# Decode pages at four rows to a partition, a page on 32 partitions, in a one-core decoder step kernel

## The chip, the cores and the metric

The kernel runs on one core of a Trainium2 chip. The metric is the device time of one execution in microseconds; lower is better.

## What is computed

One inference step of a two-layer trunk, for a prompt of 1024 rows and for 8 sample sequences of 8 new rows each. Each layer projects, runs three mixers side by side (retention, stick-breaking attention "sb", forgetting attention "fox"), gates and projects back. The sample sequences also attend to 4096 cached positions each, held in 32 pages of 128 rows; a row of a page is 5 heads of 64 float32 values. The part that matters here, cut:

```python
# stick-breaking, over 4096 cached + 8 new positions
z = einsum('bthd,bshd->bhts', q, k) * scale
ln1m = where(mask, log_sigmoid(-z), 0.0)
rc = lax.cumsum(ln1m, axis=3, reverse=True)
excl = concatenate([rc[..., 1:], zeros_like(rc[..., :1])], -1)
a = where(mask, exp(log_sigmoid(z) + excl), 0.0)
out = einsum('bhts,bshd->bthd', a, v)
# forgetting attention
s = einsum('bthd,bshd->bhts', q, k) * scale + c_q - c_k   # c = cumsum of log forget values
out = softmax(where(mask, s, -inf)) @ v
```

The first needs, for each position, a sum over all later positions; the second needs a running sum of one value per position and head.

## The kernel before

The program is written by hand, engine by engine; semaphores order the engines, and each engine does its work in the order of its own code. A layer runs eight phases: projections, retention, prompt attention and decode for sb, and the same for fox. The decode phase runs twice per layer, so four times in all. It is `decode(phase, L)` on TensorE, ScalarE and VectorE.

**Data.** For each of the 8 sequences, 32 key pages and 32 value pages are loaded in groups of 8 (`PG8`), 4 groups each. Keys go into `ringK` (two groups; one half lies in the buffer W, one in `branch`), from SyncE (`load_k`, L553); 4 of the 8 pages of the first sequence's groups come from ScalarE (`bring_keys`). Values go into `ringV` (two groups) from GpSimd (`load_values`, L730). Every page is one DMA whose 128 rows lie on 128 partitions. A key group is loaded once TensorE has turned the group that its buffer held (`kt_ready`); a value group once TensorE has used that buffer's group (`v_used`). The last two value groups come from SyncE through `ringK`.

**TensorE, for a sequence `b`** (`sequence`): it turns 20 blocks of keys (`turn_blocks`, four 128x128 transposes each, L1117), multiplies by the queries (`score`, L1139), turns the scores (`turn_rows`, L1153) so that a position is a partition and a page is a column, and between these weighs the values of the sequence before (`weigh`, L1202, 80 small matmuls a group). ScalarE and VectorE take the turned blocks out of PSUM (L1548, L2069), two banks deep.

**The sums.** For sb, VectorE computes `soft` and scans it over the 33 slots of each of 40 rows (32 pages and the new rows; `later`, L2107). `fold` on TensorE (L1169, L1170) then adds over the partitions: six matmuls of 440 columns into three PSUM banks, and VectorE adds them to `zs` (`exponents`, L2119). For fox, `page_sum` is scanned within each page, TensorE turns it (`turn_forget`, L1100: ten 128x128 transposes) and VectorE copies it to `forget` (`turned_forget`, L2012). `Steps`, called `link`, makes VectorE wait for the instruction it has just issued.

```python
sp.dma_start(ringK[g % 2][:, p * DA:(p + 1) * DA],
             cache[L, bass.ds(pg, 1)].rearrange("a s h d -> s (a h d)"))\
    .then_inc(s[f"k{g % 2}"], 16)
```

Of the kernel before, what the change touches and what calls it, by code (L numbers as in the profile page):

```python
# [28 lines left out]
P = 128  # L29
# [12 lines left out]
PAGES = 32  # L42
# [5 lines left out]
GROUPS = PAGES // PG8  # L48
HI = HA * NEW
# [84 lines left out]
def tables():  # L134
# [17 lines left out]
    t["later_page"] = (j // PAGES == i // PAGES) & (j > i)  # L152
# [47 lines left out]
DECODE_STEPS = {"sb": 3, "fox": 5}  # L200
# [33 lines left out]
def step_program(nc, x_prompt, x_sample, state_ret, cache_sb_k, cache_sb_v, cache_fox_k,  # L234
# [10 lines left out]
    with ExitStack() as ctx:  # L245
# [210 lines left out]
        forget_turned = sem("forget_turned")  # L456
        forget_ready = sem("forget_ready")
# [51 lines left out]

        def page_numbers(engine, at, n):  # L510

            span = pages[0:1, at:at + n] if isinstance(at, int) else pages[0:1, bass.ds(at, n)]
            return nc.values_load_multi_w_load_instructions(span, engines=[engine])[1]
# [8 lines left out]
        def _(sp):  # L522
# [3 lines left out]
            sp.dma_start(page_rows[:], page_table.rearrange("(a b) p -> (b p) a", a=2),  # L526
                         allow_slow_non_contiguous=True).then_inc(rows_in, 16)
# [18 lines left out]
            def load_k(L, kind, b, g, pages_of_group=PG8):  # L546
# [5 lines left out]
                for p, pg in enumerate(page_numbers(mybir.EngineType.SP, b * PAGES + g * PG8, pages_of_group)):  # L552
                    sp.dma_start(ringK[g % 2][:, p * DA:(p + 1) * DA],  # L553
                                 cache[L, bass.ds(pg, 1)].rearrange("a s h d -> s (a h d)"))\
                        .then_inc(s[f"k{g % 2}"], 16)

            def decode_loads(L, kind):
# [14 lines left out]
                for g in range(2, GROUPS):  # L572
                    sp.wait_ge(s["kt_ready"], (SEQS - 1) * BLOCKS + 5 * (g + 1))
                    for p, pg in enumerate(page_numbers(mybir.EngineType.SP, (SEQS - 1) * PAGES + g * PG8, PG8)):
                        sp.dma_start(ringK[g % 2][:, p * DA:(p + 1) * DA],
                                     CACHE[kind][1][L, bass.ds(pg, 1)].rearrange("a s h d -> s (a h d)"))\
# [71 lines left out]
        def _(pool):  # L648
# [17 lines left out]
            pool.wait_ge(rows_in, 16)  # L666
            pool.sem_inc(rows_next, 1)
            with pool.Fori(0, DEPTH) as L:
# [54 lines left out]
                def load_values(kind):  # L723

                    cache = CACHE[kind][1]
                    def load_group(b, g):

                        await_dma(dec[kind]["v_used"], b * GROUPS + g + 1)
                        for p, pg in enumerate(page_numbers(mybir.EngineType.Pool, b * PAGES + g * PG8, PG8)):
                            pool.dma_start(ringV[:, g % 2, p * DA:(p + 1) * DA],  # L730
                                           cache[L, bass.ds(pg, 1)].rearrange("a s h d -> s (a h d)"))\
# [64 lines left out]
        def _(pe):  # L796
# [271 lines left out]
            def decode(phase, L):  # L1068
# [24 lines left out]
                def turn_forget():  # L1093

                    for h in range(HA):
                        pe.wait_ge(forget_part, 2)
                        if h >= 2:
                            pe.wait_ge(forget_ready, h - 1)
                        for half in range(2):
                            ins = pe.transpose(ps[:, 6 + h % 2, half * P:(half + 1) * P], page_sum[:, half, h, :],  # L1100
                                               ident)
                        ins.then_inc(forget_turned, 1)

# [17 lines left out]
                def score(b, g):  # L1121
# [11 lines left out]
                    if g == 1 and not is_first(b):  # L1133

                        pe.wait_ge(s["soft_ready"], b)
# [1106 lines left out]
```

## Time and profile before

| | |
|---|---|
| median of 3 runs | 3598.28 us (3588.35 to 3599.67) |
| profiled execution, its own time | 3598.73 us |
| its span | 3597.2 us |
| TensorE busy | 3175.1 us, 88% |
| VectorE, ScalarE, GpSimd busy | 36%, 26%, 20% |
| mean granted TensorE clock | 0.942 |
| data read from HBM | 410.28 MB |

The profile is of one execution. The span is its stretch from the first to the last instruction; 1.5 us lie around it. Busy is the share of the span in which an engine had an instruction of the program under way; the DMA share is that of the core's 16 DMA engines, and can read slightly over 1 in short windows. The four decode phases lie at about 613 to 932, 1193 to 1504, 2398 to 2714 and 2975 to 3283 us.

### The profile page before, as it was taken

How to read it: one execution, taken by the hardware profiler on the slowest of the kernel's cores; microseconds unless marked ns; L12 is line 12 of the kernel's file. 1: busy time of each engine (PE TensorE's matmuls, PEld its weight loads, DVE VectorE, ACT ScalarE, POOL GpSimd, SP SyncE). 2: the span in 40 equal slices, each digit the busy share in tenths (PEclk: the TensorE clock that was granted, in tenths of full speed). 3: DMA queues.
4: the chain of work that ended last, by engine and by line, in shares of the span. 5: the costliest groups of instructions: out<-in, count | busy, mean ns of one | idle time of the engine just before them, and what ended most of it. 6: DMA issues, size and time to landing. Idle time of an engine off the chain costs nothing. (4 is left out here: it accounts for less than half of the span.)

```text
span 3597.2 us, 67796 instructions
## 1 busy us (share of the span) xinstructions
PE 3175.1 (88%) x25256; PEld 1967.1 (55%) x25256; DVE 1310.9 (36%) x2842; ACT 939.9 (26%) x1740; POOL 709.8 (20%) x1250
## 2 busy tenths in 40 slices
PE   6999989888889788799989999988889887877998
PEld 4566655455656455444455566655556554554443
DVE  3225055444324444211241350644443244442221
ACT  2012233333225333111021121434332253331110
POOL 0000033244210144300000000433441102452000
PEclk9999999999999899899999999999999898998999
DMA  5011102788320598610131011028882206994102
GB/s 170 27 35 35 43 18 73 228 286 280 102 75 1 167 296 281 225 57 14 47 98 33 24 43 49 1 95 260 269 289 63 69 1 220 294 308 155 56 30 73
DMA packets 268656, 439.67 MB, mean 122 GB/s; under 512 B 48817, under 2 KB 216402, under 8 KB 268338
## 3 DMA queue, kind: packets, MB, share of 16 engines
q1 hardware_dynamic: 205810, 239.96, 20.9%
q0 software_dynamic: 55744, 189.25, 16.0%
q10 hardware_dynamic: 6912, 7.87, 0.6%
q8 instruction: 126, 2.06, 0.2%
q14 instruction: 64, 0.52, 0.0%
HBM read 410.28 MB, written 26.65 MB: 121 GB/s over the span
## 5 line engine op out<-in xcount | busy, mean ns | idle before, releaser
L854 PE MATMUL ps<-W,xT 128*128 128x320 f32 (+7 forms) x5120 | 1485.9, 464 | 12.2 <-DVEq L470 11.5
L854 PEld LDWEIGHTS ps<-W,xT 128*128 128x128 f32 (+1 forms) x5120 | 853.5, 183 | 579.1 <-issue 288.5
L730 POOL DMA_DIRECT2D branch<-in_cache_fox_v_dram x480 | 258.9, 539 | 588.3 <-issue 546.7
L730 POOL DMA_DIRECT2D branch<-in_cache_sb_v_dram x480 | 258.4, 538 | 375.7 <-issue 334.9
L1117 PE MATMUL ps<-C,W 128*128 128x128 f32 x1280 | 203.1, 304 | 71.3 <-DMA W<-in_cache_fox_k_dram 25.5
L1548 ACT ACTIVATE branch<-ps 128x512 f32<-128x512 f32 x288 | 165.3, 595 | 360.0 <-PE ps L1117 360.0
L995 PE MATMUL ps<-branch 64*128 64x512 f32 (+7 forms) x480 | 207.9, 560 | 51.3 <-POOLq L470 27.6
L1117 PE MATMUL ps<-C,branch 128*128 128x128 f32 x1280 | 193.4, 294 | 66.7 <-DMA branch<-in_cache_fox_k_dram 23.2
L1202 PE MATMUL ps<-branch 128*8 128x64 f32 x9920 | 183.5, 234 | 63.8 <-DMA branch<-in_cache_fox_v_dram 28.6
L1117 PEld LDWEIGHTS ps<-C,W 128*128 128x128 f32 x1280 | 154.2, 153 | 137.1 <-issue 57.7
L1117 PEld LDWEIGHTS ps<-C,branch 128*128 128x128 f32 x1280 | 146.6, 148 | 148.6 <-issue 100.3
L1139 PE MATMUL ps<-branch,work 128*32 128x512 f32 x896 | 226.7, 625 | 0.8
L1202 PEld LDWEIGHTS ps<-branch 128*8 128x8 f32 x9920 | 159.6, 99 | 88.2 <-issue 34.2
L2069 DVE COPY branch<-ps 128x512 f32<-128x512 f32 x160 | 107.8, 688 | 188.9 <-PE ps L1117 188.9
L1556 ACT ACTIVATE work<-ps 128x512 f32<-128x512 f32 x160 | 92.2, 597 | 316.8 <-PE ps L1139 316.8
L683 POOL DMA_DIRECT2D out_dram<-work x32 | 17.7, 552 | 743.1 <-ACT work L1364 549.0
L995 PEld LDWEIGHTS ps<-branch 64*128 64x128 f32 (+1 forms) x480 | 82.6, 203 | 132.2 <-issue 65.5
L1939 DVE TENSOR_TENSOR_SCAN branch<-branch 128x1024 f32<-128x1024 f32 (+7 forms) x80 | 108.9, 1361 | 77.6 <-POOL branch L720 60.9
L1139 PE MATMUL ps<-W,work 128*32 128x512 f32 x384 | 135.3, 648 | 1.6 <-issue 1.6
L1153 PE MATMUL ps<-C,work 128*128 128x128 f32 x640 | 102.3, 293 | 24.2 <-ACT work L1556 24.2
L2084 DVE COPY branch<-ps 128x64 f32<-128x64 f32 x256 | 46.3, 226 | 203.9 <-PE ps L1153 153.0
L1772 DVE TENSOR_TENSOR work<-ps,branch 128x512 f32<-128x512 f32 (+1 forms) x40 | 25.5, 638 | 250.8 <-PE ps L854 250.5
(244 smaller groups left out, 3380.3 us busy)
## 6 DMA issues: line engine op xcount, KB each, us to landing
branch<-in_cache_sb_v_dram POOLq DMA_DIRECT2D x480, 160.0 KB, 4.4
branch<-in_cache_fox_v_dram POOLq DMA_DIRECT2D x480, 160.0 KB, 4.2
W<-in_cache_sb_k_dram SPq DMA_DIRECT2D x248, 160.0 KB, 3.5
W<-in_cache_fox_k_dram SPq DMA_DIRECT2D x248, 160.0 KB
branch<-in_cache_sb_k_dram SPq DMA_DIRECT2D x240, 160.0 KB, 4.5
branch<-in_cache_fox_k_dram SPq DMA_DIRECT2D x240, 160.0 KB, 4.3
W<-in_w_in_dram SPq DMA_DIRECT2D x14, 1280.0 KB, 6.4
W<-in_w_in_dram SPq DMA_DIRECT2D x9, 1536.0 KB, 7.3
```

Source lines behind the costliest of these rows:

```text
L730: pool.dma_start(ringV[:, g % 2, p * DA:(p + 1) * DA], cache[L, bass.ds(pg, 1)].rearrange("a s h d -> s (a h d)"))\
L854: ins = pe.matmul(out, src[:, k, t * P:t * P + R], W[W_OF[seg]][:, k, a:z], start=(k == 0), stop=(k == kc - 1), **place)
L995: ins = pe.matmul(ps[:, 2 * (u % 2) + c // 512, 0:w], qT[q, a, t * P:(t + 1) * P], kT[q, a, c:c + w], start=True, stop=True)
L1117: ins = pe.transpose(ps[:, n % 2, m * P:(m + 1) * P], ringK[g % 2][:, at:at + P], ident)
L1139: ins = pe.matmul(ps[q:q + 32, bank, :], q_now[:, kk, :], kT_d[(5 * g + kk) % SLOTS], start=True, stop=True, tile_position=(0, q), skip_gr ...
L1153: ins = pe.transpose(ps[:, 6 + j % 2, m * P:(m + 1) * P], z_rows[:, 2 if j == 4 else j % 2, m * P:(m + 1) * P], ident)
L1202: ins = pe.matmul(out(h, a), pr[:, h, :, g * PG8 + first + p], values[:, c:c + HD], start=False, stop=False, tile_position=(0, 32 * a), sk ...
L1548: act.activation(kT_d[n % SLOTS], ps[:, n % 2, :], ACT.Copy).then_inc(s["kt_act"], 1)
L1556: act.activation(z_rows[:, 2 if j == 4 else j % 2, :], ps[:, 3 if j == 4 else (5 if j % 2 else 2), :], ACT.Copy)\
L1939: link(dve.tensor_tensor_scan(prod[:, e:SEQ][:, ::-1], r[:, ::-1], r[:, ::-1], 1.0, ALU.mult, ALU.bypass))
L2069: dve.tensor_copy(kT_d[n % SLOTS], ps[:, n % 2, :]).then_inc(s["kt_dve"], 1)
L2084: dve.tensor_copy(by_pair[:, j, 2 * NEW * kk:2 * NEW * (kk + 1), :, 0], src[:, kk, 0:2 * NEW])
```

## The change

A page now lies on 32 partitions, four consecutive rows of 1280 bytes side by side on each: page `p` of a group goes to partitions 32(p mod 4) onward, and four pages fill the columns that four pages filled before. In the score layout a partition now belongs to one of four pages, and its 32 slots are 8 quads: the four slots of a quad are four consecutive positions of a page, and the next quad is four pages further on. For sb the scan over the slots thus sums the later positions of the quad and of the later quads of the same partition, and `fold` adds what the other partitions hold, one value per quad, from every fourth slot. For fox, the per-page sums are turned by VectorE in 32x32 blocks.

```diff
+QUAD = 4
+QUADS = PAGES // QUAD
-    t["later_page"] = (j // PAGES == i // PAGES) & (j > i)
+    page_of = QUAD * (r % QUADS) + r // 32
+    t["later_page"] = (j // QUADS % 4 == i // QUADS % 4) & (page_of[:, None] > page_of[None, :])
-DECODE_STEPS = {"sb": 3, "fox": 5}
+DECODE_STEPS = {"sb": 5, "fox": 5}
+        def page_place(ring, p):
+            return ring[32 * (p % QUAD):32 * (p % QUAD + 1), p // QUAD * QUAD * DA:(p // QUAD + 1) * QUAD * DA]
+        def page_of(cache, L, pg):
+            return cache[L, bass.ds(pg, 1)].rearrange("a (s r) h d -> s (a r h d)", r=QUAD)
-            sp.dma_start(page_rows[:], page_table.rearrange("(a b) p -> (b p) a", a=2),
-                         allow_slow_non_contiguous=True).then_inc(rows_in, 16)
+            by_quad = page_table.rearrange("(x b) (q a) -> a b q x", x=2, a=QUAD)
+            for a in range(QUAD):
+                sp.dma_start(page_rows[32 * a:32 * (a + 1), :], by_quad[a],
+                             allow_slow_non_contiguous=True).then_inc(rows_in, 16)
# load_k; the same edit in the last values (SyncE), bring_keys (ScalarE) and load_values (GpSimd)
-                    sp.dma_start(ringK[g % 2][:, p * DA:(p + 1) * DA],
-                                 cache[L, bass.ds(pg, 1)].rearrange("a s h d -> s (a h d)"))\
+                    sp.dma_start(page_place(ringK[g % 2], p), page_of(cache, L, pg))\
                         .then_inc(s[f"k{g % 2}"], 16)
# TensorE: turn_forget (ten transposes) is gone
-                    elif kind == "fox":
-                        turn_forget()
                     turn_blocks(b, range(10, 13))
                     if before is None and kind == "fox":
-                        pe.wait_ge(forget_ready, HA)
+                        pe.wait_ge(forget_part, 2)
# TensorE, score
-                    if g == 1 and not is_first(b):
-                        pe.wait_ge(s["soft_ready"], b)
# TensorE, turn_rows
-                    elif not is_first(b):
+                    elif j == 0 and not is_first(b):
                         pe.wait_ge(s["soft_ready"], b)
# TensorE, fold for sb
-                        for c in range(3):
-                            cols = slice(c * 440, c * 440 + 440)
-                            pe.matmul(ps[:, 5 + c, 0:440], const("earlier"), soft[:, cols], start=True, stop=False)
-                            ins = pe.matmul(ps[:, 5 + c, 0:440], const("negones"), later[:, cols], start=False,
-                                            stop=True)
-                        ins.then_inc(s["expo_ready"], 1)
+                        quads = later.rearrange("p (r s) -> p r s", s=SLOT)[:, :, 0:SLOT:QUAD]
+                        out = ps[:, 6, 0:HI * (QUADS + 1)].rearrange("p (r q) -> p r q", r=HI)
+                        pe.matmul(out, const("before"), quads, start=True, stop=False, skip_group_check=True)
+                        pe.matmul(out[:, :, 0:QUADS], const("earlier"), quads[:, :, 1:], start=False, stop=True,
+                                  skip_group_check=True).then_inc(s["expo_ready"], 1)
# VectorE, turned_forget
-                for h in range(HA):
-                    dve.wait_ge(forget_turned, h + 1)
-                    dve.tensor_copy(forget[:, h, :], ps[:, 6 + h % 2, 0:2 * P]).then_inc(forget_ready, 1)
+                dve.wait_ge(forget_part, 2)
+                for half in range(2):
+                    for h in range(HA):
+                        rows_of = page_sum[:, half, h, :].rearrange("p (s r) -> p r s", r=QUAD)
+                        to = forget[:, h, half * P:(half + 1) * P].rearrange("p (j r) -> p r j", r=QUAD)
+                        for k in range(QUAD):
+                            link(dve.transpose(to[:, k, :], rows_of[:, k, :]))
# VectorE, soften for sb: one more pass
                         dve.tensor_tensor_scan(later[:, ::-1], reset[:, ::-1], soft[:, ::-1], 0.0, ALU.mult,
                                                ALU.add).then_inc(s["sum_ready"], 1)
+                        dve.wait_ge(s["sum_ready"], b + 1)
+                        link(dve.tensor_tensor(zs, zs, later, ALU.subtract))
# VectorE, exponents for sb
-                        z3 = zs.rearrange("p (c n) -> p c n", c=3)
-                        dve.tensor_tensor(z3, z3, ps[:, 5:8, 0:440], ALU.add).then_inc(s["soft_ready"], 1)
+                        others = ps[:, 6, 0:HI * (QUADS + 1)].rearrange("p (r q) -> p r q", r=HI)
+                        zq = zr[:, :, 0:PAGES].rearrange("p r (q k) -> p r q k", k=QUAD)
+                        link(dve.tensor_tensor(zq, zq, bc(others[:, :, 0:QUADS], [P, HI, QUADS, QUAD]), ALU.subtract))
+                        dve.tensor_tensor(zr[:, :, PAGES], zr[:, :, PAGES], others[:, :, QUADS], ALU.subtract)\
+                            .then_inc(s["soft_ready"], 1)
```

In the order of TensorE's instructions, the piece around the sb `fold` of a sequence (L1117 and L1114 are `turn_blocks`, `C` holds the constants) reads before:

```order
L1117 MATMUL ps<-C,branch 128x128 x12
L1139 MATMUL ps<-branch,work 32x512 x5
L1117 MATMUL ps<-C,branch 128x128 x8
L1169 MATMUL ps<-branch,C 128x440
L1170 MATMUL ps<-branch,C 128x440
L1169 MATMUL ps<-branch,C 128x440
L1170 MATMUL ps<-branch,C 128x440
L1169 MATMUL ps<-branch,C 128x440
L1170 MATMUL ps<-branch,C 128x440
```

and now:

```order
L1114 MATMUL ps<-C,branch 128x128 x12
L1133 MATMUL ps<-branch,work 32x512 x5
L1114 MATMUL ps<-C,branch 128x128 x8
L1163 MATMUL ps<-branch,C 128x360
L1164 MATMUL ps<-branch,C 128x40x8
```

Six matmuls of 440 columns became one of 360 and one of 320, in the same place.

On VectorE, in the first sequence of a fox decode (`prepare`), the piece behind the memsets of PSUM reads before:

```order
L2049 MEMSET ps 128x128
L2050 MEMSET ps 128x128
L2012 COPY work<-ps 128x256 x5
L2069 COPY branch<-ps 128x512
L2084 COPY branch<-ps 128x16x4 x2
```

and now:

```order
L2043 MEMSET ps 128x128
L2044 MEMSET ps 128x128
L2006 STREAM_TRANSPOSE work<-branch 128x32 x40
L2063 COPY branch<-ps 128x512
L2078 COPY branch<-ps 128x16x4 x2
```

Forty linked transposes stand where five copies stood, ahead of the copy (L2069, now L2063) that takes a turned key block out of PSUM.

## Rows read from the trace of the kernel before

**Rows 1.** The page: the span.
```profile
span 3597.2 us, 67796 instructions
```

**Rows 2.** Windows inside the four decodes: busy us of each engine, PEclk, DMA share, GB/s.
```profile
650.00:880.00 230.00, 195.77 (x2922) 122.88 (x2922) 102.96 (x240) 87.30 (x132) 99.00 (x184) 0.96 0.85 274
1236.00:1455.00 219.00, 178.44 (x2944) 115.37 (x2941) 91.37 (x253) 69.94 (x117) 101.30 (x188) 0.92 0.88 284
2443.00:2664.00 221.00, 191.79 (x2899) 120.70 (x2898) 96.62 (x235) 83.15 (x128) 100.36 (x187) 0.96 0.86 279
3022.00:3232.00 210.00, 171.40 (x2937) 108.50 (x2936) 91.29 (x252) 68.40 (x116) 101.11 (x188) 0.96 0.90 294
```

**Rows 3.** Timeline of PE: first and seventh fold of each phase, once the sixth.
```profile
657.86 1.00 PE L1169 MATMUL ps<-branch,C 128*128 128x440 f32 x2
...
881.78 0.90 PE L1169 MATMUL ps<-branch,C 128*128 128x440 f32 x2
...
1236.71 0.41 PE L1176 MATMUL ps<-small,C 40*128 40x40 f32 x2
...
1422.05 0.41 PE L1176 MATMUL ps<-small,C 40*128 40x40 f32 x2
...
1454.50 0.41 PE L1176 MATMUL ps<-small,C 40*128 40x40 f32 x2
...
2443.63 1.00 PE L1169 MATMUL ps<-branch,C 128*128 128x440 f32 x2
...
2663.94 0.90 PE L1169 MATMUL ps<-branch,C 128*128 128x440 f32 x2
...
3021.98 0.41 PE L1176 MATMUL ps<-small,C 40*128 40x40 f32 x2
...
3231.68 0.41 PE L1176 MATMUL ps<-small,C 40*128 40x40 f32 x2
```

**Rows 4.** Line L1202: what PE waited for before it, us and times.
```profile
  DMA branch<-in_cache_sb_v_dram: 60.8, 28
```

**Rows 5.** DMA queues, window 650 to 880: packets, MB, share of 16 engines.
```profile
q1 hardware_dynamic: 28711, 32.69, 44.2%
q0 software_dynamic: 8832, 30.16, 40.6%
```

**Rows 6.** The page, DMA issues: issuing queue, count, KB each, us to landing.
```profile
branch<-in_cache_sb_v_dram POOLq DMA_DIRECT2D x480, 160.0 KB, 4.4
...
O<-in_x_sample_dram POOLq DMA_DIRECT2D x1, 256.0 KB, 18.5
```

**Rows 7.** Timeline of POOL at the program's start.
```profile
4.73 0.57 POOL L662 DMA_DIRECT2D O<-in_x_sample_dram  x1
```

**Rows 8.** Windows at the program's start, columns as in Rows 2.
```profile
14.00:16.00 2.00, 0.00 (x0) 0.00 (x0) 0.00 (x0) 1.97 (x4) 0.00 (x0) 1.00 1.03 415
...
19.00:20.00 1.00, 0.00 (x0) 0.00 (x0) 0.00 (x0) 0.36 (x2) 0.00 (x0) 1.00 1.08 246
20.00:21.00 1.00, 0.00 (x0) 0.00 (x0) 0.00 (x0) 0.00 (x0) 0.00 (x0) 1.00 1.04 206
```

**Rows 9.** Timeline of PE: the first row of one fold, and the first behind it.
```profile
769.34 0.90 PE L1169 MATMUL ps<-branch,C 128*128 128x440 f32 x2
...
773.77 1.04 PE L1117 MATMUL ps<-C,W 128*128 128x128 f32 x8
```

**Rows 10.** Timeline of DVE: the instruction that waits for that fold.
```profile
773.97 1.53 DVE L2119 TENSOR_TENSOR branch<-branch,ps 128x1320 f32<-128x1320 f32 x1 [6.60 <-PE ps L1170]
```

**Rows 11.** Timeline of DVE in the first sequence of fox.
```profile
1204.67 1.07 DVE L2039 COPY work<-C 64x64 f32<-64x64 f32 x5
1205.78 1.38 DVE L2042 TENSOR_SCALAR work<-work,small 64x64 f32<-64x64 f32 x5
...
1208.59 0.76 DVE L2012 COPY work<-ps 128x256 f32<-128x256 f32 x2
...
1210.97 0.42 DVE L2012 COPY work<-ps 128x256 f32<-128x256 f32 x1 [0.36 <-PE ps L1100]
```

More of the change, by code:

```diff
@@ L455, in step_program @@
         forget_part = sem("forget_part")
-        forget_turned = sem("forget_turned")
-        forget_ready = sem("forget_ready")
         mixed_turned = sem("mixed_turned")
@@ L574, in decode_loads @@
                     for p, pg in enumerate(page_numbers(mybir.EngineType.SP, (SEQS - 1) * PAGES + g * PG8, PG8)):
-                        sp.dma_start(ringK[g % 2][:, p * DA:(p + 1) * DA],
-                                     CACHE[kind][1][L, bass.ds(pg, 1)].rearrange("a s h d -> s (a h d)"))\
+                        sp.dma_start(page_place(ringK[g % 2], p), page_of(CACHE[kind][1], L, pg))\
                             .then_inc(s[f"v_last{g % 2}"], 16)
@@ L665, in _ @@
                 pool.wait_ge(arrived_x, 16)
-            pool.wait_ge(rows_in, 16)
+            pool.wait_ge(rows_in, 16 * QUAD)
             pool.sem_inc(rows_next, 1)
@@ L729, in load_group @@
                         for p, pg in enumerate(page_numbers(mybir.EngineType.Pool, b * PAGES + g * PG8, PG8)):
-                            pool.dma_start(ringV[:, g % 2, p * DA:(p + 1) * DA],
-                                           cache[L, bass.ds(pg, 1)].rearrange("a s h d -> s (a h d)"))\
+                            pool.dma_start(page_place(ringV[:, g % 2], p), page_of(cache, L, pg))\
                                 .then_inc(v_in[kind][g % 2], 16)
@@ L1091, in new_scores @@
                                       start=True, stop=True).then_inc(page_carry, 1)
-                def turn_forget():
-                    for h in range(HA):
[L1096 to L1102, printed above, removed]
                 def turn_blocks(b, blocks):
@@ L1535, in bring_keys @@
                     for p, pg in enumerate(numbers, PG8 - BY_ACT):
-                        nc.scalar.dma_start(ringK[g % 2][:, p * DA:(p + 1) * DA],
-                                            CACHE[kind][0][L, bass.ds(pg, 1)].rearrange("a s h d -> s (a h d)"))\
+                        nc.scalar.dma_start(page_place(ringK[g % 2], p), page_of(CACHE[kind][0], L, pg))\
                             .then_inc(s[f"k{g % 2}"], 16)
@@ L2008, in turned_forget @@
             def turned_forget():
-                for h in range(HA):
-                    dve.wait_ge(forget_turned, h + 1)
-                    dve.tensor_copy(forget[:, h, :], ps[:, 6 + h % 2, 0:2 * P]).then_inc(forget_ready, 1)
+                dve.wait_ge(forget_part, 2)
[5 more added lines that the diff above has]
+                            link(dve.transpose(to[:, k, :], rows_of[:, k, :]))
             def decode(phase, L):
```

## The prediction

> **What bounds the kernel now.** The execution that was profiled took 3598.7 us, 0.4 us over the median of the runs, around a span of 3597.2 us [rows 1]. The change touches the four decode phases, so I read those alone, and first the windows inside them [rows 2]. TensorE is busy for 81 to 87% of these stretches, and the DMA engines for 85 to 90%, at 274 to 294 GB/s; the share times 16 engines gives 322 to 327 GB/s while they are busy (274/0.85, 284/0.88, 279/0.86, 294/0.90), mean 324. Neither has much left. Next the rhythm: the starts of the fold, first and seventh of each phase, with six intervals between them [rows 3]. That is 223.92/6 = 37.3 us a sequence for the first sb decode, 36.3 for the first fox, 36.7 and 34.95 for the second layer; mean 36.3. One sequence needs 64 pages (32 of keys, 32 of values) of 160 KB [rows 6], 10.49 MB; in 36.3 us that is 289 GB/s. At 324 GB/s the pages alone need 32.4 us. Third, who makes TensorE wait: the longest entry in front of the value matmuls is a value page that had not landed, 60.8 us in 28 waits for the sb decodes alone [rows 4]. So in the steady part both are near their limit and the loads are what is late at the end of a group. Anything that takes a tenth off the DMA rate shows in the time; anything taken off TensorE shows only as far as the loads keep up.
>
> **The change, part by part.**
>
> *The page loads.* Bytes and DMA count stay. What changes is the run length (1280 to 5120 bytes) and the reach: 32 partitions instead of 128. For the run length there is a row. Inside the sb decode the SyncE queue moved 32.69 MB in 28711 packets with 44.2% of the 16 engines over 230 us, and the GpSimd queue 30.16 MB in 8832 packets with 40.6% [rows 5]. That is 1.1 KB and 3.4 KB a packet, but 20.1 and 20.2 GB/s per engine: three times the packet bought nothing per byte. A gain remains possible, since the value packets are still made of 1280-byte rows: at the program's start, where one stream has 4 KB rows, the rate is 415 GB/s at a share of 1.03 [rows 8]. Above 324 that is +24% at most; I take none of it as the base and keep it for a rival.
>
> For the reach, the nearest row is the sample input, 256 KB into 64 partitions. It is issued last on its queue at 4.73 us [rows 7] and lands 18.5 us later [rows 6], at 23.2 us. As the queue comes to it, the rate of all DMAs together falls from 415 to 246 and 206 GB/s while the share stays at 1.04 to 1.08 [rows 8]: the engines are as busy as before and move half. So a transfer to half of the partitions or less goes at half the rate, and holds up the other queue beside it. That the 64 partitions are the cause is my reading; another weight load ran in the same window.
>
> The Trainium skill has a rule for this ("SBUF — State Buffer", section "Door 1: The DMA port swizzle"): partitions 0 to 63 reach only the eight even SBUF ports and 64 to 127 only the odd ones, 32 partitions reach no fewer than 64, and two transfers to different halves in flight gained 6% over one. Its figure for eight ports, 218 GB/s, would make an interval of 10.49/0.218 = 48.1 us. The 206 GB/s of the trace agree with that figure.
>
> Of every four pages in a queue two now go to partitions 0 to 63 and two to 64 to 127. Two queues are at work, keys and values. If their current pages lie in the same half, I take 206 GB/s; if in different halves, nothing is in the way and I take today's 324. Each is as likely as the other, so by time the mean is 2/(1/206 + 1/324) = 252 GB/s while busy. The loads are then the bound, so the share will rise; it is 0.90 at best now [rows 2] and I take 0.95: 239 GB/s, 10.49/0.239 = 43.9 us a sequence. Against 36.3 that is +7.6 us, over 6 intervals in 4 phases: **+182 us**. Bounds: all time in the same half gives 206 x 0.95 = 196 GB/s, 53.5 us, +413 us; no conflict at all gives the fast rival below. The first sequence of each phase (no values to weigh, fewer loads) and the piece behind the seventh fold (no keys to load) I leave as they are, since they need about half the rate.
>
> *The sb fold.* Six matmuls of 440 columns take 773.77 - 769.34 = 4.43 us [rows 9]; 680 columns of 2640 take 1.15 at the same rate, saving 3.3 us. Their operand now steps by four elements, for which no row here has a price; between free and twice as slow the saving is 3.3 to 2.1. In the 6 intervals it lies beside loads that are later than TensorE, worth nothing in the forecast. Only behind the last fold of each sb phase is it exposed: **-7 us** in two. VectorE gets a subtraction over 1320 elements (1.53 us by its like, [rows 10]), which lies beside the fold, and a 40-element one. It waited 6.60 us for the fold there [rows 10], so this cover holds.
>
> *The forget values of fox.* TensorE loses ten transposes, VectorE five copies, which it ran from 1208.59 to 1211.39, 2.8 us with waits [rows 11]. It gets forty linked transposes of 128x32. The nearest linked rows are 5 in 1.07 us and 5 in 1.38 [rows 11], 0.21 and 0.28 each; 0.21 gives 8.6 us, so +5.8 (to +8.2 at 0.28, down to +1 if they take 0.1). Behind them in VectorE's order stands the copy of key block 11; TensorE needs it before block 13, and the first sequence is not bound by loads. So it is on the path: **+11 us** in two layers.
>
> *At nothing:* three more small DMAs of the page table at the start (GpSimd needs them only before its first loop, when the inputs land later), shorter waits in `score` and `turn_rows` (TensorE waits for the loads instead), and fewer rows for GpSimd to describe.
>
> Sum: 3598.7 + 182 - 7 + 11 = **3785 us**.
>
> **The rivals.**
> - *The loads get faster and TensorE is the bound* (not slower). The mechanism: 5 KB runs lift the busy rate toward 415 GB/s and the two halves do not collide, because packets of different pages mix. It decides where the loads need no more than 33 us, which is 318 GB/s, or 345 while busy at a share of 0.92. For it: the 415 GB/s of [rows 8], with 4 KB rows. Against it: the equal rates of [rows 5] and the 206. The price: a fox sequence with few waits takes 1454.50 - 1422.05 = 32.5 us [rows 3], which I take for TensorE's own time; an sb sequence has the new fold of 1.15 us where fox has 0.41, so 33.2. Against today's 37.3, 36.7, 36.3 and 34.95 that is 6 x (4.1 + 3.5 + 3.8 + 2.5) = 83 us less, and with +11 and -7 it is 3520 us. Chance 0.23.
> - *The change does nothing for the loads*, neither run length nor reach: the interval stays where the loads put it and 3.3 us of TensorE go unseen. 3598.7 + 4, within 3590 to 3610. For it: [rows 5]. Against it: [rows 8]. Chance 0.08.
> - *The two queues always collide*, or each queue alone runs at half rate and the queues do not add up: 196 GB/s, 3598.7 + 413 + 4 = 4016 us. For it: in the windows of [rows 8] the second queue, which went to all partitions, was held up too. Chance of 3970 or more 0.11.
>
> The forecast, between these, has 0.58. A measurement of this kernel can tell about 0.3%, 11 us, from no change. Faster by more 0.23, within 0.08, slower 0.69. The range leaves out the collision of both queues and the far side of the fast rival: 3515 to 3970. It is wide because cases of both signs are real; the forecast's own range is 3695 to 3935 (a busy rate between 275 and 220 GB/s, at 0.95).
>
> **What would show it.** In windows inside the decodes: GB/s near 240 with the DMA share at 0.95 or above, where it is 274 to 294 at 0.85 to 0.90 now. Fold starts 44 us apart. Waits of TensorE for both K and V pages several times today's, and a lower granted clock. The mean packet on both queues 5 KB, and fewer GB/s per engine. The fold 1.2 us long, forty transposes near 8.6 us and a TensorE wait of some 6 us behind them. It is wrong if the busy rate is 300 GB/s or more: then the halves do not collide. If the rate is near 206 at a full share, the two queues' pages do not mix.

## The result, and the profile after

| | before | changed kernel |
|---|---|---|
| median | 3596.28 us (4 runs) | 3878.09 us (4 runs, 3868.41 to 3883.11) |
| profiled execution, its own time | 3598.73 us | 3874.97 us |
| ratio | | 1.078 [1.075, 1.081] |
| mean granted TensorE clock | 0.942 | 0.903 |

The changed kernel is 7.8% slower. Its profiled execution is 276.2 us longer than the one of before, 90 us more than the 186 forecast. The page gives the span and the two queues over the whole program (packets, MB, share of 16 engines):

```profile
span 3873.4 us, 67583 instructions
...
q1 hardware_dynamic: 106018, 239.96, 24.7%
q0 software_dynamic: 55744, 189.25, 20.4%
```

Windows inside the four decodes, columns as in [rows 2]:

```profile
706.00:940.00 234.00, 173.12 (x2380) 106.53 (x2379) 91.27 (x207) 69.60 (x107) 80.84 (x166) 0.86 1.01 229
1350.00:1604.00 254.00, 175.82 (x2645) 115.88 (x2649) 82.81 (x227) 62.55 (x103) 83.53 (x171) 0.83 1.01 227
2598.00:2870.00 272.00, 202.86 (x2816) 125.69 (x2820) 106.33 (x241) 82.93 (x126) 93.70 (x192) 0.85 1.01 230
3290.00:3520.00 230.00, 162.38 (x2505) 107.35 (x2490) 77.64 (x216) 57.20 (x97) 79.88 (x164) 0.85 1.02 233
```

The last two columns carry the main reading. Before, the DMA engines were busy 85 to 90% of the time and moved 274 to 294 GB/s [rows 2]. Now they are busy all of the time and move 227 to 233. TensorE's share falls from 81 to 87% to 69 to 75%, and the granted clock, 0.92 to 0.96 before, is 0.83 to 0.86 in these windows. Over the whole program TensorE is idle for 628.3 us where it was idle for 422.1, and busy for 3245.1 where it was 3175.1, with fewer instructions and the lower clock: 206 and 70 us of the 276. The two queues of the first of these windows:

```profile
q0 software_dynamic: 7849, 26.84, 50.9%
q1 hardware_dynamic: 7854, 26.77, 49.8%
```

26.84 MB in 50.9% of 16 engines over 234 us is 14.1 GB/s per engine, and the key queue has 14.4, where both had 20 [rows 5]. The mean size of a packet record says little here: on the value queue it is 3.4 KB before and after, though the runs grew fourfold. A third of the packets are small. This is the window 650 to 880 us of before, then 706 to 940 us now:

```profile
DMA packets 37552, 62.97 MB, mean 274 GB/s; under 512 B 6129, under 2 KB 31655, under 8 KB 37543
```

```profile
DMA packets 15706, 53.67 MB, mean 229 GB/s; under 512 B 5235, under 2 KB 5235, under 8 KB 15703
```

Without those under 512 B a packet now has 5.1 KB on average on both queues. Before, the 25526 packets between 512 B and 2 KB, times 1280 bytes, make the key queue's 32.7 MB. The 5888 between 2 and 8 KB make the value queue's 30.16 MB, so its packets had 5.1 KB already, though its rows were 1280 bytes.

First and seventh fold on the timeline of PE; as in [rows 3] there are six intervals between the two rows of a phase. `976.54` and `1623.32` are the eighth folds of the first two phases:

```profile
664.49 1.41 PE L1163 MATMUL ps<-branch,C 128*128 128x360 f32 x2
...
934.30 1.32 PE L1163 MATMUL ps<-branch,C 128*128 128x360 f32 x2
...
976.54 1.57 PE L1163 MATMUL ps<-branch,C 128*128 128x360 f32 x2
...
1308.89 0.41 PE L1169 MATMUL ps<-small,C 40*128 40x40 f32 x2
...
1580.36 0.41 PE L1169 MATMUL ps<-small,C 40*128 40x40 f32 x2
...
1623.32 0.65 PE L1169 MATMUL ps<-small,C 40*128 40x40 f32 x2
...
2586.90 1.41 PE L1163 MATMUL ps<-branch,C 128*128 128x360 f32 x2
...
2856.71 1.32 PE L1163 MATMUL ps<-branch,C 128*128 128x360 f32 x2
...
3232.38 0.41 PE L1169 MATMUL ps<-small,C 40*128 40x40 f32 x2
...
3501.81 0.41 PE L1169 MATMUL ps<-small,C 40*128 40x40 f32 x2
```

A sequence takes 44.97, 45.25, 44.97 and 44.90 us, against 37.32, 36.30, 36.72 and 34.95. With these starts the 276.2 us fall into three parts:

| part of the program | us more |
|---|---|
| first to seventh fold, four phases: 45.9 + 53.7 + 49.5 + 59.7 | 208.8 |
| seventh to eighth fold: 9.5 + 10.6 + 10.2 + 10.1 (32.3 to 33.2 each before, 42.2 to 43.3 now) | 40.5 |
| all the rest: start to first fold +6.6, eighth fold to the next phase's first +10.1, +6.8, +7.4, last to the end -4.0 | 26.9 |

What TensorE's matmuls waited for, by line: the key transposes (L1117, now L1114) and the value matmuls (L1202, now L1195); us, times, and the longest wait.

```profile
PE ps L1114 <- DMA W<-in_cache_fox_k_dram: 81.4, 16, 8.1
PE ps L1114 <- DMA branch<-in_cache_sb_k_dram: 77.7, 28, 4.3
PE ps L1114 <- DMA branch<-in_cache_fox_k_dram: 70.1, 28, 4.2
PE ps L1114 <- DMA W<-in_cache_sb_k_dram: 48.1, 15, 7.4
PE ps L1195 <- DMA branch<-in_cache_fox_v_dram: 42.2, 12, 8.3
PE ps L1195 <- DMA branch<-in_cache_sb_v_dram: 38.0, 10, 10.4
```

The four key rows add up to 277 us, where the same four of before add up to 77; the two value rows to 80, where they were 57. So the key pages are where nearly all of the 206 us of new idle time is. The 60.8 us in 28 waits of [rows 4] add the waits of the weight loads, which run beside the matmuls, to those of the matmuls; the matmuls alone waited 28.5 us in 12 waits for the sb value pages:

```profile
PE ps L1202 <- DMA branch<-in_cache_sb_v_dram: 28.5, 12, 6.6
```

### The profile page after: what moved, and what is told of

The parts are those of the page before. It is cut to its first block and busy times, and to the rows that moved or that the text cites. A ratio compares the mean times of both kernels' runs of the same rounds, so it can differ in the third digit from the quotient of the medians.

```text
span 3873.4 us, 67583 instructions
## 1 busy us (share of the span) xinstructions
PE 3245.1 (84%) x25108; PEld 2016.6 (52%) x25108; DVE 1356.5 (35%) x2944; ACT 940.7 (24%) x1740; POOL 662.1 (17%) x1250
## 5 line engine op out<-in xcount | busy, mean ns | idle before, releaser
L862 PE MATMUL ps<-W,xT 128*128 128x320 f32 (+7 forms) x5120 | 1483.9, 464 | 12.2 <-DVEq L471 11.5
L862 PEld LDWEIGHTS ps<-W,xT 128*128 128x128 f32 (+1 forms) x5120 | 852.6, 183 | 577.9 <-issue 287.5
L1114 PE MATMUL ps<-C,W 128*128 128x128 f32 x1280 | 229.4, 335 | 163.4 <-DMA W<-in_cache_fox_k_dram 81.4
L739 POOL DMA_DIRECT2D branch<-in_cache_fox_v_dram x480 | 235.1, 490 | 762.8 <-issue 711.7
L1114 PE MATMUL ps<-C,branch 128*128 128x128 f32 x1280 | 225.0, 329 | 158.9 <-DMA branch<-in_cache_sb_k_dram 77.7
L739 POOL DMA_DIRECT2D branch<-in_cache_sb_v_dram x480 | 235.2, 490 | 523.2 <-issue 471.6
L1114 PEld LDWEIGHTS ps<-C,W 128*128 128x128 f32 x1280 | 175.9, 170 | 240.6 <-issue 146.5
L1114 PEld LDWEIGHTS ps<-C,branch 128*128 128x128 f32 x1280 | 170.7, 166 | 247.7 <-issue 193.9
L1195 PE MATMUL ps<-branch 128*8 128x64 f32 x9920 | 198.6, 245 | 95.5 <-DMA branch<-in_cache_fox_v_dram 42.2
L1003 PE MATMUL ps<-branch 64*128 64x512 f32 (+7 forms) x480 | 210.6, 566 | 49.8 <-POOLq L471 26.9
L1133 PE MATMUL ps<-branch,work 128*32 128x512 f32 x896 | 243.5, 670 | 3.7 <-issue 3.0
L1195 PEld LDWEIGHTS ps<-branch 128*8 128x8 f32 x9920 | 172.8, 104 | 122.4 <-DMA branch<-in_cache_fox_v_dram 47.1
L2063 DVE COPY branch<-ps 128x512 f32<-128x512 f32 x160 | 107.9, 688 | 324.0 <-PE ps L1114 323.9
L1133 PE MATMUL ps<-W,work 128*32 128x512 f32 x384 | 151.3, 723 | 1.6 <-issue 1.6
```

What stands on the lines that cost most here:

```text
L739: pool.dma_start(page_place(ringV[:, g % 2], p), page_of(cache, L, pg))\
L862: ins = pe.matmul(out, src[:, k, t * P:t * P + R], W[W_OF[seg]][:, k, a:z], start=(k == 0), stop=(k == kc - 1), **place)
L1003: ins = pe.matmul(ps[:, 2 * (u % 2) + c // 512, 0:w], qT[q, a, t * P:(t + 1) * P], kT[q, a, c:c + w], start=True, stop=True)
L1114: ins = pe.transpose(ps[:, n % 2, m * P:(m + 1) * P], ringK[g % 2][:, at:at + P], ident)
L1133: ins = pe.matmul(ps[q:q + 32, bank, :], q_now[:, kk, :], kT_d[(5 * g + kk) % SLOTS], start=True, stop=True, tile_position=(0, q), skip_gr ...
L1195: ins = pe.matmul(out(h, a), pr[:, h, :, g * PG8 + first + p], values[:, c:c + HD], start=False, stop=False, tile_position=(0, 32 * a), sk ...
```

## The experiments

Two theories stood at the start. *Reach*: a page on 32 adjacent partitions is written at half the rate. *Something else*: few partitions in themselves, longer runs, or the new sums. In each title stand the median and the ratio to the kernel before, run beside it (3593.0 to 3596.2 us). In the runs *loads alone*, *sums alone*, *short runs*, *every fourth partition*, *half the height*, *keys on 32* and the second without links, the sums belong to another layout than the pages, so their results are those of wrong positions; the work is the same, and they show time only.

### The loads alone: 3892.8 us, 1.083 [1.079, 1.086]

The kernel before with the changed kernel's loads and nothing else, in all four places that load pages (one of them shown):

```diff
-                    sp.dma_start(ringK[g % 2][:, p * DA:(p + 1) * DA],
-                                 cache[L, bass.ds(pg, 1)].rearrange("a s h d -> s (a h d)"))\
+                    sp.dma_start(page_place(ringK[g % 2], p), page_of(cache, L, pg))\
```

> The kernel before with only the page loads changed: a page goes to 32 partitions in runs of 5120 bytes; all arithmetic is as before, so scores, position sums and outputs of the decode belong to the wrong positions. Theory 'reach' (32 adjacent partitions take the DMA engines to about half their rate and both queues collide): nearly the whole loss is here, 3840 to 3880 us, 225 to 235 GB/s inside the decodes at a DMA share of 1.0. Theory 'arithmetic' (much of the 280 us is the new fold, the subtraction and the forty transposes): 3700 us or less.

```profile
664.00:930.00 266.00, 205.64 (x2888) 129.14 (x2888) 97.04 (x235) 82.25 (x126) 91.30 (x186) 0.90 1.00 229
```

The loads account for the whole loss, 13 us more than the range that was expected: the same 229 GB/s at a full share, intervals of 44.4 to 45.8 us. The rest of the change takes 15 us off this.

### The sums alone: 3585.4 us, 0.998 [0.996, 0.999]

The changed kernel with the old place of a page:

```diff
-            return ring[32 * (p % QUAD):32 * (p % QUAD + 1), p // QUAD * QUAD * DA:(p // QUAD + 1) * QUAD * DA]
+            return ring[:, p * DA:(p + 1) * DA]
-            return cache[L, bass.ds(pg, 1)].rearrange("a (s r) h d -> s (a r h d)", r=QUAD)
+            return cache[L, bass.ds(pg, 1)].rearrange("a s h d -> s (a h d)")
```

> The changed kernel with the page loads of before (128 partitions, 1280-byte runs); its position sums and forget values then belong to the wrong positions. Theory 'reach': back to the time of before, give or take the arithmetic: fold 2.9 us shorter in 16 sequences, at most -46, forget values at most +18; so 3560 to 3615, and near 3600 if the loads bound the sb decodes before. Theory 'arithmetic': well above 3650.

```profile
658.00:867.00 209.00, 179.42 (x2839) 110.33 (x2838) 108.53 (x246) 81.76 (x125) 99.25 (x186) 0.96 0.90 294
```

The sb intervals fall to 34.9 and 35.1 us, from 37.3 and 36.7: 12 x 2.0 = 24 us. The fox intervals, 35.3 and 34.9, are 1.1 us below 36.3 and 34.95 in sum, another 7 us, but this looks like scatter: the two add up to 70.1 here, to 71.3 before, and to 71.8 to 72.1 in the other three kernels below with wide or spread pages. The median falls by 9 us only, the profiled execution by 17. The stretches from the last value matmul of an sb decode to the first fox fold, where the forget values are turned, give back 7.5 and 5.2 us of it. So the smaller fold is worth something in the steady part with these loads, where I had it at nothing.

### Short runs in the same place: 3946.4 us, 1.097 [1.093, 1.102]

Each page on 32 adjacent partitions, but four separate runs of 1280 bytes on each:

```diff
-            return ring[32 * (p % QUAD):32 * (p % QUAD + 1), p // QUAD * QUAD * DA:(p // QUAD + 1) * QUAD * DA]
+            at = p // QUAD * QUAD * DA
+            return ring[32 * (p % QUAD):32 * (p % QUAD + 1), at:at + QUAD * DA].rearrange("s (r c) -> s r c", r=QUAD)
-            return cache[L, bass.ds(pg, 1)].rearrange("a (s r) h d -> s (a r h d)", r=QUAD)
+            return cache[L, bass.ds(pg, 1)].rearrange("a (r s) h d -> s r (a h d)", r=QUAD)
```

> The changed kernel; a page still goes to 32 partitions, but as four runs of 1280 bytes each (rows s, 32+s, 64+s, 96+s of the page), so rows lie on other places than the sums expect. Theory 'reach': the time of the changed kernel, 3850 to 3900, since the ports do not care for the length of a run. Theory 'run length' (one 5120-byte descriptor is itself slow): back towards 3600 to 3700.

```profile
669.00:953.00 284.00, 195.10 (x2843) 122.64 (x2842) 107.56 (x247) 82.63 (x126) 102.58 (x186) 0.86 1.05 217
```

217/1.05 = 207 GB/s while busy, against 229/1.01 = 227 for the changed kernel. The loss does not need the long runs; they work against it, and add about 10% to the rate. Both theories missed here: 3946 us lies above the 3850 to 3900 of 'reach' and far from the 3600 to 3700 of 'run length'. The gain is mostly on the keys: in the same window their queue (q1) has 12.5 GB/s per engine with short runs, against 14.4 in the changed kernel, the value queue 13.5 against 14.1.

```profile
q1 hardware_dynamic: 27652, 31.47, 55.3%
q0 software_dynamic: 8832, 30.16, 49.0%
```

### Long runs on every fourth partition: 3599.5 us, 1.002 [1.000, 1.003]

Still 32 partitions and 5120-byte runs, but spread over the whole height:

```diff
-            return ring[32 * (p % QUAD):32 * (p % QUAD + 1), p // QUAD * QUAD * DA:(p // QUAD + 1) * QUAD * DA]
+            return ring[p % QUAD:P:QUAD, p // QUAD * QUAD * DA:(p // QUAD + 1) * QUAD * DA]
```

> The changed kernel; page p goes to every fourth partition (p mod 4, then steps of 4), still 32 partitions and runs of 5120 bytes, so each page reaches all of the SBUF; the sums expect another order. Theory 'reach' in its plain form (what counts is over how much of the SBUF one page is spread): 3500 to 3620, with over 300 GB/s while busy. If instead it matters which DMA engine writes to which partitions (two engines that meet at the same place), only part comes back: 3650 to 3850. Theory 'few partitions' (any 32 are slow): 3870.

```profile
660.00:860.00 200.00, 167.11 (x2699) 103.38 (x2699) 98.63 (x239) 74.56 (x115) 92.65 (x176) 0.96 0.82 289
```

One slice decides it. The number of partitions, the run length and the work are those of the changed kernel, and 279 us are gone. "Few partitions" falls; what is left is which ones. The DMA share is even lower than before (0.82 for 289 GB/s), so the rate while busy is 352 GB/s.

The Trainium skill ("SBUF — State Buffer", section "Door 1: The DMA port swizzle") has a rule for which partitions share a port; worked out by it, every fourth partition reaches all 16 ports, and 32 adjacent ones 8. The trace agrees: 352 GB/s while busy for the one and 227 for the other.

### Half the height, two rows each: 3812.0 us, 1.060 [1.057, 1.064]

A page on 64 adjacent partitions in runs of 2560 bytes, the halves taking turns from page to page:

```diff
-            return ring[32 * (p % QUAD):32 * (p % QUAD + 1), p // QUAD * QUAD * DA:(p // QUAD + 1) * QUAD * DA]
+            return ring[64 * (p % 2):64 * (p % 2 + 1), p // 2 * 2 * DA:(p // 2 + 1) * 2 * DA]
-            return cache[L, bass.ds(pg, 1)].rearrange("a (s r) h d -> s (a r h d)", r=QUAD)
+            return cache[L, bass.ds(pg, 1)].rearrange("a (s r) h d -> s (a r h d)", r=2)
```

> The changed kernel with a page on 64 partitions, two rows of 1280 bytes side by side (even pages on partitions 0-63, odd on 64-127), so rows lie on other places than the sums expect. Theory 'half': 64 adjacent partitions are no better than 32, but the half changes after every page, as often as it can: between the run 'alternate' (3799) and the changed kernel, 3780 to 3880 us, share 1.0, about 235 GB/s. If the rate goes with the number of partitions (64 twice as good as 32): 3650 us or less.

```profile
670.00:900.00 230.00, 176.13 (x2550) 108.05 (x2552) 93.67 (x219) 72.08 (x110) 86.74 (x168) 0.86 1.02 240
```

Twice the partitions bring 240 GB/s, 235 while busy. The next experiment, which also changes halves with every page and has 32 partitions, moves 239, 244 while busy. So within a half more partitions bring nothing that shows. The runs are half as long here, which works the other way (above), and the two were not separated; the doubling that "the rate goes with the number" asks for is excluded.

### The order of the pages: 3798.5 us (1.057 [1.053, 1.060]) and 3879.6 us (1.079 [1.074, 1.084])

Only the issue order inside a group of 8 changes. In *alternate* each page lies in the other half than the one ahead of it; in *blocked* four pages in a row go to one half. The same loop stands in the other places that load pages (cut):

```diff
+        def order_of(n):
+
+            return [4 * (i // 4) + (0, 2, 1, 3)[i % 4] for i in range(n)]
-                for p, pg in enumerate(page_numbers(mybir.EngineType.SP, b * PAGES + g * PG8, pages_of_group)):
+                numbers = page_numbers(mybir.EngineType.SP, b * PAGES + g * PG8, pages_of_group)
+                for p in order_of(pages_of_group):
+                    pg = numbers[p]
# blocked: the same, with
+            return [(0, 1, 4, 5, 2, 3, 6, 7)[i] for i in range(8)] if n == 8 else list(range(n))
```

> The changed kernel, every page in the same place, but issued in the order 0, 2, 1, 3, 4, 6, 5, 7 within a group, so that a queue changes between partitions 0-63 and 64-127 after every page or two instead of after exactly two. Theory 'lockstep' (the engines go through the pages side by side and only a small lag between two engines would separate them): the shorter stretches let some engines slip apart, 3780 to 3860 us. Theory 'no mixing at all': 3870 to 3885, as the changed kernel.

> The changed kernel, every page in the same place, but a group of eight is issued as 0, 1, 4, 5, 2, 3, 6, 7, so four pages in a row go to one half. Theory 'lockstep': longer stretches in one half, at least as slow, 3875 to 3920 us, near 218 GB/s. Theory 'no mixing at all': 3870 to 3885. Faster than 3850 would speak against both.

Windows of the first sb decode, *alternate* first, then *blocked*:

```profile
665.00:890.00 225.00, 172.01 (x2489) 107.73 (x2488) 93.74 (x218) 72.57 (x110) 78.33 (x160) 0.88 0.98 239
```

```profile
665.00:930.00 265.00, 193.25 (x2742) 117.97 (x2734) 107.40 (x245) 80.97 (x124) 90.09 (x184) 0.87 1.01 226
```

In *alternate* the halves change after every page without exception, more regularly than its expectation says. The rate rises to 239/0.98 = 244 GB/s while busy from 227, and the time falls by 80 us. So it matters which page follows in the same queue, which fits engines that work on neighbouring pages at once (the records don't show that directly). Four in a row cost no more than two: the pairs of the changed kernel are already the bad case. Neither order comes near the 3599 us of the spread pages.

### Keys on 32 partitions, values on 128: 3777.0 us, 1.050 [1.046, 1.055]

```diff
-                            pool.dma_start(page_place(ringV[:, g % 2], p), page_of(cache, L, pg))\
+                            pool.dma_start(ringV[:, g % 2, p * DA:(p + 1) * DA],
+                                           cache[L, bass.ds(pg, 1)].rearrange("a s h d -> s (a h d)"))\
```

> The changed kernel with the value pages alone laid over 128 partitions as before (values are then weighed with other positions' weights); the key pages stay on 32. If only the bytes that go to 32 partitions are slow, half of them, the mean of 225 and 324 GB/s by time is 266 and a sequence takes about 40 us: 3740 to 3780 us. If a slow key packet holds up the value packets behind it on every engine, it stays near 3850.

The queues in the window 665 to 890 us:

```profile
q1 hardware_dynamic: 8105, 27.64, 53.8%
q0 software_dynamic: 7679, 26.22, 45.0%
```

Over 225 us the key queue has 14.3 GB/s per engine, as in the changed kernel. The value queue has 16.2, though nothing about its own pages differs from before, when it had 20.2 [rows 5]. So a queue with a narrow reach slows the other queue's wide transfers too, though less than its own. The time alone does not decide it: 3777 us is the upper end of the 3740 to 3780 expected if only a queue's own bytes suffered. The intervals (41.0 to 42.8 us) lie between the 40 of that case and the 45 if all suffered.

### The forty transposes without their links: 3883.8 us (1.080 [1.077, 1.082]) and 3573.1 us (0.993 [0.991, 0.995])

One link behind the last transpose instead of forty, once in the changed kernel, once in it with the old loads:

```diff
-                            link(dve.transpose(to[:, k, :], rows_of[:, k, :]))
+                            ins = dve.transpose(to[:, k, :], rows_of[:, k, :])
+                link(ins)
```

> The changed kernel with a wait behind the last of the forty transposes alone. VectorE's piece falls from 11.7 to about 5.3 us a layer. In the profile TensorE waited there for a key page (6.43 us), so if the loads are the bound from the first sequence on, nothing is to be seen: within 6 us of 3878. If the piece is on the path, -12 us.

> The run 'loads_128_on_after' (3585) with a wait behind the last transpose alone; positions as in that run. Here the loads do not cover the first fox sequence: 6.4 us less in each layer if VectorE's piece is on the path, 3573 to 3580 us; 3585 if it is covered even so.

The timeline of DVE in the changed kernel, then the same place and TensorE's wait in the kernel without links:

```profile
1269.35 11.67 DVE L2006 STREAM_TRANSPOSE work<-branch 128x32 f32<-128x32 f32 x40
1281.06 0.69 DVE L2063 COPY branch<-ps 128x512 f32<-128x512 f32 x1
```

```profile
1269.34 4.74 DVE L2006 STREAM_TRANSPOSE work<-branch 128x32 f32<-128x32 f32 x40
...
1275.38 2.92 PE L1114 MATMUL ps<-C,W 128*128 128x128 f32 x12 [7.16 <-DMA W<-in_cache_fox_k_dram]
```

The links cost 6.9 us a layer on VectorE. In the changed kernel leaving them out buys nothing (3883.8 us beside 3878.1), since TensorE waits 7.16 us for a key page there, where it waited 6.43 with the links. With the old loads it buys 12 us by the medians (3573.1 against 3585.4). The two profiled executions differ by 1 us only (3580.3, the slowest of its six, and 3581.5), so the traces can't confirm the size: in them the stretch with the transposes is 3.4 and 1.7 us shorter. It is the lowest time here, 0.7% under the kernel before, but its sums are those of the other layout, so it is not a kernel to use.

### Spread pages with all the arithmetic: 3590.2 us, 0.999 [0.997, 1.001]

The run with every fourth partition left the sums as they were for the other layout. This one computes the whole step for it: the tables that say which partition is later follow a new key, the new rows' slot keeps the natural order, the fold becomes three matmuls, and the turned forget sums are put in place by one permuting matmul a head. The transposes have no links. Parts of the edit are cut:

```diff
+    key = 32 * (r % QUAD) + r // QUAD
-    t["earlier"] = j < i
+    t["earlier"] = key[:, None] < key[None, :]
+    t["later"] = key[:, None] > key[None, :]
+    t["spread"] = r[:, None] == key[None, :]
-            return ring[32 * (p % QUAD):32 * (p % QUAD + 1), p // QUAD * QUAD * DA:(p // QUAD + 1) * QUAD * DA]
+            return ring[p % QUAD:P:QUAD, p // QUAD * QUAD * DA:(p // QUAD + 1) * QUAD * DA]
# the fold's three matmuls and VectorE's new order are left out here
+                        pe.matmul(ps[:, 6 + h % 2, 0:2 * P], const("spread"), forget[:, h, :], start=True,
+                                  stop=True).then_inc(forget_turned, 1)
```

> The whole computation with pages on every fourth partition: the order of the fold's tables follows (three matmuls, 320, 320 and 40 columns), the forty transposes run without a wait behind each, and a permuting matmul per head puts the forget values in place. Theory 'reach' with the arithmetic as measured: 3570 to 3600 us. If the transposes cost what they cost because of their waits, VectorE's piece falls from 11.7 to 4 to 8 us with the copies.

A window of the first sb decode, and the queues in it:

```profile
665.00:875.00 210.00, 178.41 (x2848) 109.41 (x2848) 105.94 (x244) 80.64 (x125) 97.54 (x186) 0.97 0.82 290
```

```profile
q1 hardware_dynamic: 8969, 30.67, 41.1%
q0 software_dynamic: 8826, 30.14, 40.8%
```

22.2 and 22.0 GB/s per engine, against 20.1 and 20.2: where the reach is whole, the rate per engine is 9 to 10% higher. The longer runs are the likely reason; the place of a page differs too, and no run with short runs on every fourth partition separates them. The time doesn't show the gain, because the share falls with it: 290 GB/s at 0.82, where the wide pages with the changed kernel's sums moved 294 at 0.90. So a transfer is faster while it runs, and the engines are idle more. One candidate for what holds them up is SyncE's issue of eight key pages, longer here than in the kernel before; the timelines of its queue, this kernel first:

```profile
745.09 5.43 SPq L570 DMA_DIRECT2D W<-in_cache_sb_k_dram  x8
```

```profile
762.23 4.41 SPq L553 DMA_DIRECT2D W<-in_cache_sb_k_dram  x8
```

That this is the cause was argued and not tried.

## Why the prediction was right, and where it was off

The forecast was 3785 us, its own range 3695 to 3935; the profiled execution took 3875. The likeliest case came true, by its mechanism. All of the 90 us that it missed lie on one side: +27 in the six intervals, +40 in the seventh, +23 in the rest. Step by step:

**What bounds the kernel: right.** "Anything that takes a tenth off the DMA rate shows in the time": the rate fell by about a fifth, and the time followed in every interval.

**The reach: right.** The reading of the sample input [rows 7, 8] carried over. That the 64 partitions were the cause there was called a reading; the runs on 32, 64 and every fourth partition settle it for the pages: 227, 235 and 352 GB/s while busy. "Half the rate" was too much, since 227 is 70% of the 324 of before. The 206 GB/s were taken from a window of 1 us and not divided by its share of 1.04 as the 324 were by theirs; so divided they are 198. No run kept every page in one half, so the rate of that case alone stays open. The nearest, with four pages in a row, has 226/1.01 = 224.

**The loads, +182 us: mis-sized, and the mean was of the wrong thing.** The step took the key page and the value page in flight as two coins and gave the case of different halves today's full 324 GB/s, so 252 GB/s while busy and 239 after a share of 0.95. Measured: 227 while busy at a share of 1.01, so 229. The rate while busy was 11% too high and the share 6% too low, and that the forecast of the interval came so near is partly luck, because the two errors cancel in part. The order experiments show what failed: neighbouring pages of the same queue matter as much as the other queue, and changing halves at every page gives 244, far from 324. Different halves do not add up to the full rate in either order tried. The interval is 45.0 us where 43.9 stood, so the six intervals cost +209.

The Trainium skill ("SBUF — State Buffer", sections "Door 1: The DMA port swizzle" and "Can I just issue two DMAs to hit both halves?") gives 218 GB/s for eight ports and 6% more for two transfers to different halves. The traces have 227 for pairs of pages and 8% more (244/227) where the half changes with every page, so the Trainium skill's figures were nearer than my mean, which had nothing but a coin between 206 and 324.

**The piece behind the seventh fold, left as it was: wrong, +40 us.** The step said "no keys to load" and half the rate. From the seventh fold to the eighth the first phase moved this (queues, 934 to 976 us):

```profile
q0 software_dynamic: 1402, 4.80, 51.6%
q1 hardware_dynamic: 1394, 4.72, 51.2%
```

9.5 MB in 42 us, nearly a whole sequence's 10.49: behind the keys SyncE carries on with the last two value groups, and the piece is as bound by its loads as the six before it. With seven intervals instead of six my own 7.6 us each would have given +213. This was the cheapest error to avoid: the code says that those values come from SyncE.

**First sequences, also left: wrong, +37 us.** The first sb fold starts 6.6 us later, and from the last value matmul of a decode to the first fold of the next one it is +12.4, +8.2 and +9.8 us. The kernel with the loads alone has +6.2 there and +14.1, +7.5 and +11.0, so this too is the loads. The ends of the four phases and of the program give back 10 us, which leaves the 26.9 of the table.

**The sb fold: mostly right.** The stepped operand costs twice as much a column:

```profile
751.14 1.32 PE L1163 MATMUL ps<-branch,C 128*128 128x360 f32 x2
752.29 1.31 PE L1164 MATMUL ps<-branch,C 128*128 128x320 f32 x2
753.64 1.49 DVE L2116 TENSOR_TENSOR branch<-branch,ps 128x1280 f32<-128x1280 f32 x1 [4.38 <-PE ps L1164]
```

The first 360 columns take 1.15 us, where 440 adjacent ones took 4.43/6 = 0.74 [rows 9]. From the start of the fold to VectorE's instruction behind it are 2.50 us, where they were 4.63 [rows 9, 10]: a saving of 2.1 us, which was the lower of the two bounds. VectorE still waits for it (4.38 us), so its new subtraction is covered. "Worth nothing in the six intervals" holds beside slow loads. With the old ones it was worth 2.0 us a sequence. Behind the last fold of an sb phase the saving did come, at its lower bound: from that fold to the first matmul of the next phase (L854, now L862) are 17.8 and 18.2 us, where there were 20.1 and 20.5, so -4.7 us in two where the forecast had -7.

**The forget values, +11 us: the size low, the place wrong.** They took 11.67 us, 0.29 each with its wait, where 8.6 was taken; the upper of the two rates in [rows 11] was the nearer. But "the first sequence is not bound by loads" failed: TensorE waits for a key page there, and taking 7 us out changed nothing. With the old loads the term is real: the two stretches grow by 7.5 and 5.2 us, 12.7 in all where +11 stood.

**Run length "bought nothing": wrong, hidden by the slower reach.** [rows 5] compares packet records, not runs: the value queue's large packets had 5.1 KB with 1280-byte rows too. Within a half 5120-byte runs give 227 against 207 GB/s, and with whole reach 22.2 against 20.1 GB/s per engine. In "what would show it", the 5 KB mean packet came only without the small third of the packets (5.1 KB; the mean of all is 3.4 on both queues). The full share, fewer GB/s per engine and the lower clock came. The waits on keys are 3.6 times those of before, the waits on values 1.4 times, not several. A wait of 6.4 us came behind the forty transposes as forecast, but for a key page.

**The rivals.** *Loads faster, TensorE the bound*: it fell on the halves. Its other leg, faster runs, is likely real, and even with whole reach the time is 3590 us and not 3520, at a share of 0.82. *Nothing for the loads* and *always colliding* (53.5 us an interval) lie on either side of the 45.0 measured.

## What to carry to other kernels

When the DMA engines are the bound, spread a transfer over the whole height of the memory. If longer runs are wanted, take every fourth partition rather than a contiguous quarter: the same bytes in the same runs took 3599 us the one way and 3878 the other, and neither of two other orders of issue made up for it. Read the DMA share and the GB/s together: here a share at 1.0 with GB/s that fell meant slower transfers, and a lower share with the same GB/s meant faster transfers with more idle time between them. And when a resource becomes the bound, price every stretch that uses it, the first and last turns of the loop too.

## What the hardware showed that was not expected

- A narrow queue slows a wide one: with keys on 32 adjacent partitions, values on 128 fell from 20.2 to 16.2 GB/s per engine.
- Changing halves at every page gives 8% over pairs (244 against 227 GB/s while busy); four pages in a row cost no more than two (3879.6 against 3878.1 us).
- Within a half 5120-byte runs beat 1280-byte ones by 10% (227 against 207 GB/s while busy). With whole reach the gap is about the same (22.2 against 20.1 GB/s per engine), with the place of a page changed as well.
- A float32 operand of TensorE that steps by four elements took 1.15 us for 360 columns, where 440 adjacent ones took 0.74.
- A linked 128x32 transpose on VectorE costs 0.29 us, an unlinked one 0.12 (4.74 us for 40).
